# Expert rows u and v fetched by one 8 KB gather instead of two of 4 KB, with four tokens by 32 experts in a slot

## The edit

`u` and `v` are one table with rows of 8 KB, and one indirect DMA brings both halves of 128 experts' rows: four tokens by 32 experts in every slot, ring of eight slots of 8 KB a partition. Since a dot now needs the token's `h` on the 32 partitions of its experts, one-hot matmuls with 32 rows (`picks`) spread `h` into PSUM and ScalarE copies it to `hb`, for each block of slots with the same tokens (4, 12, 16 or 8 slots). Dots, GELU, weights, the 128x32 matrices (`masks` times weights, on VectorE) and sums are made for every four slots (a quad), and four slots are freed together once their sums are done. The order of the tiles is 0 to 4. The residual `x` enters the PSUM sums by an identity matmul. Queries of tiles 0 and 1 are computed each on its own, for 128 tokens instead of 256, so that their weights are loaded for each of the two tiles; the sub-keys come with those pieces (1.125 MB instead of 1 MB). Part B's front work is placed in the first 185 ticks, at an even rate.

```diff
-LEAD = 34
-ROW = 129
+QUAD = 4
+PIECE = 2304
 GROUPS_A = 2 * HEADS
-GROUPS_SAMPLE = GROUPS_A + HEADS
-GROUPS_LAST = GROUPS_SAMPLE + HEADS // 2
-GROUPS = GROUPS_LAST + HEADS
+GROUPS_LAST = 3 * HEADS
+GROUPS_SAMPLE = 4 * HEADS
+GROUPS = GROUPS_SAMPLE + HEADS // 2
 
 
 GATHERS = GROUPS * GROUP
 UNITS = GROUPS // 2
-TICKS = GATHERS + LEAD + GROUP
-
-RATE_FIRST, RATE_A, RATE_B = 2.0, 1.6, 1.3
-ATTENTION_COST, SELECT_COST = 1.2, 0.75
-
-
-NORM_TILES = (0, 1, 2, 3, 4, 0, 1, 2, 3, 4, 0, 1, 2, 4, 3)
+TICKS = GATHERS + 16
+
+FRONT_TICKS = 185
+ATTENTION_COST = 1.2
+
+
+NORM_TILES = (0, 1, 2, 3, 4) * 3
...
+def slots_of_tile(t):
+
+    n = units_of_tile(t)
+    parts = [n[:1], n[1:]] if t == 0 else [n]
+    return [(t, u, i, c) for us in parts for i in range(8) for u in us for c in range(QUAD)]
+
+
+SLOTS = [s for t in range(TILES) for s in slots_of_tile(t)]
+LAST_SLOT = [max(s for s, x in enumerate(SLOTS) if x[0] == t) for t in range(TILES)]
+BLOCKS = [s for s in range(GATHERS) if s == 0 or (SLOTS[s][0], SLOTS[s][2]) != (SLOTS[s - 1][0], SLOTS[s - 1][2])]
...
+        uv_ring = sb("uv_ring", [P, RING, 2 * D])
+        hb_23 = sb("hb_23", [P, 2, D])
+        hb = [qx[:, 0:D], qx[:, D:2 * D], hb_23[:, 0, :], hb_23[:, 1, :]]
+        picks = sb("picks", [P, 8, P])
+        masks = sb("masks", [P, 8, 32])
...
         @block.gpsimd
         def _(pool):
-            def copy_indices(g):
-
-                pool.wait_ge(selected, select_number[g] + 1)
-                if g >= 2:
-                    for i in range(RING):
-                        pool.wait_ge(u_landed[i], 16 * ((g - 1) * GROUP // RING))
-                nc.gpsimd.tensor_copy(idx_u[:, g % 2, :], experts[:, g * GROUP:g * GROUP + GROUP]).then_inc(
-                    idx_copied, 1)
-                pool.wait_ge(idx_copied, g + 1)
-
-            def gather_u(i):
-                g, j = divmod(i, GROUP)
-                if j == 0:
-                    copy_indices(g)
-                if i >= RING:
-                    pool.wait_ge(u_free, i - RING + 1)
+            for s, (t, n, i, c) in enumerate(SLOTS):
+                if s >= RING and c == 0:
+                    pool.wait_ge(quad_free, (s - RING) // QUAD + 1)
+                if SLOTS.index((t, n, 0, 0)) == s:
+                    used(pool, ("turned", n))
+                column = UNIT * (n - units_of_tile(t)[0]) + QUAD * i + c
                 nc.gpsimd.indirect_dma_start(
-                    u_ring[:, i % RING, :], None, peer_u,
-                    bass.IndirectOffsetOnAxis(idx_u[:, g % 2, j:j + 1], 0)).then_inc(u_landed[i % RING], 16)
-
-            def gather_v(i):
-                n, j = divmod(i, UNIT)
-                if j == 0:
-                    used(pool, ("places_t", n))
-                if i >= RING:
-                    pool.wait_ge(v_free, (i - RING) // 4 + 1)
-                nc.gpsimd.indirect_dma_start(
-                    v_ring[:, i % RING, :], None, peer_v,
-                    bass.IndirectOffsetOnAxis(idx_v[:, n % 2, j:j + 1], 0)).then_inc(v_landed[i % RING], 16)
-
-            for tick in range(GATHERS + LEAD):
-                if tick < GATHERS:
-                    gather_u(tick)
-                if tick >= LEAD:
-                    gather_v(tick - LEAD)
+                    uv_ring[:, s % RING, :], None, peer_uv,
+                    bass.IndirectOffsetOnAxis(idx_t[:, t % 2, column:column + 1], 0)).then_inc(
+                        uv_landed[s % RING], 16)
...
+                elif kind == "base":
+
+                    t = item[1]
+                    if t >= 2:
+                        pe.wait_ge(collected, t - 1)
+                    used(pe, ("wout", part_of(t), 3, t))
+                    for half in range(2):
+                        for low in range(0, ROWS[t], 32):
+                            mm = nc.tensor.matmul(summed[t % 2][half][low:low + 32, :], ident[:, low:low + 32],
+                                                  x_of(t)[:, 512 * half:512 * half + 512], start=True, stop=False)
+                    mm.then_inc(based, 1)
+                elif kind == "hb":
+
+                    b = item[1]
+                    t, _n, i, _c = SLOTS[BLOCKS[b]]
+                    if b == 0:
+                        pe.wait_ge(const_loaded, 16 * 3)
+                    pe.wait_ge(normed, 5 + t + 1)
+                    for half in range(2):
+                        for c in range(QUAD):
+                            job = ("hb", b, half, c)
+                            ps = take_bank(job)
+                            low = 32 * c
+                            done(nc.tensor.matmul(ps[:], picks[low:low + 32, i, :],
+                                                  h2_of(t)[low:low + 32, 512 * half:512 * half + 512],
+                                                  start=True, stop=True), job)
...
-            def expert_sums(n, i):
-
-                t = tile_of_unit(n)
-                mine = units_of_tile(t)
-                k = COLLECTED.index(t)
-                if n == mine[0] and i == 0 and k >= 2:
-                    pe.wait_ge(collected, k - 1)
-                if i == 0:
-                    used(pe, ("spread", n))
-                q = 8 * n + i
+            def expert_sums(q):
+
+                t = SLOTS[QUAD * q][0]
                 strips = 4 if t < 4 else 2
-                for c in range(4):
-                    pe.wait_ge(v_landed[(4 * q + c) % RING], 16 * ((4 * q + c) // RING + 1))
+                pe.wait_ge(weights_ready, q + 1)
                 for half in range(2):
-                    for c in range(4):
+                    for c in range(QUAD):
                         low = 32 * (c % strips)
-                        mm = nc.tensor.matmul(summed[sums_of(t)][half][low:low + 32, :],
-                                              spread[:, P * i + 32 * c:P * i + 32 * c + 32],
-                                              v_ring[:, (4 * q + c) % RING, 512 * half:512 * half + 512],
-                                              start=(n == mine[0] and i == 0 and c < strips),
-                                              stop=(n == mine[-1] and i == 7 and c >= 4 - strips))
-                mm.then_inc(v_free, 1)
+                        mm = nc.tensor.matmul(summed[t % 2][half][low:low + 32, :],
+                                              spread[:, q % 2, 32 * c:32 * c + 32],
+                                              uv_ring[:, (QUAD * q + c) % RING,
+                                                      D + 512 * half:D + 512 * half + 512],
+                                              start=False, stop=(QUAD * q + 3 == LAST_SLOT[t] and c >= QUAD - strips))
+                mm.then_inc(quad_free, 1)
 
             pe.wait_ge(const_loaded, 16)
             for item in before:
                 front(item)
             for tick in range(TICKS):
-                if tick >= LEAD + 3 and (tick - LEAD) % 4 == 3 and tick < GATHERS + LEAD:
-                    expert_sums(*divmod((tick - LEAD) // 4, 8))
+                if tick % QUAD == 1 and QUAD < tick <= GATHERS + 1:
+                    expert_sums(tick // QUAD - 1)
...
+                elif kind == "hb":
+                    b = item[1]
+                    if b == 0:
+                        act.wait_ge(based, 2)
+                        act.wait_ge(normed, 7)
+                    for half in range(2):
+                        for c in range(QUAD):
+                            job = ("hb", b, half, c)
+                            if b and half == 0:
+                                act.wait_ge(dots_done, BLOCKS[b] - QUAD + c + 1)
+                            full(act, job)
+                            copy_out(job, hb[c][:, 512 * half:512 * half + 512], bank_of(job)[:])
...
+            def gelu(q):
+                act.wait_ge(dots_done, QUAD * q + QUAD)
+                nc.scalar.activation(dots_sb[:, q % 2, :], dots_sb[:, q % 2, :], ACT.Gelu).then_inc(gelu_ready, 1)
 
             act.wait_ge(const_loaded, 16)
             for item in before:
                 front(item)
             for tick in range(TICKS):
-                if tick and tick % GROUP == 0 and tick <= GATHERS:
-                    gelu(tick // GROUP - 1)
+                if tick and tick % QUAD == 0 and tick <= GATHERS:
+                    gelu(tick // QUAD - 1)
...
-            def dot(i):
-                g, j = divmod(i, GROUP)
-                dve.wait_ge(u_landed[i % RING], 16 * (i // RING + 1))
-                u = u_ring[:, i % RING, :]
-                nc.vector.scalar_tensor_tensor(u, u, 1.0, group_h(g), ALU.mult, ALU.mult,
-                                               accum_out=dots_sb[:, g % 2, j:j + 1]).then_inc(u_free, 1)
-
-            def weigh(g):
-
-                dve.wait_ge(gelu_ready, g + 1)
-                n, half = divmod(g, 2)
-                if half == 0 and n >= 2:
-                    full(dve, ("spread", n - 2))
```

(131 more changed lines are left out.)

163 lines of the change are left out of this document (63 added, 100 removed).

## What the kernel has to compute

```python
x = x + merge_out(ya, yb, ga, gb, w_a_out, w_b_out, w_out)
x = x + peer_ffn(rms_norm(x, g_ffn), w_pq, sub_keys, u, v)
...
def peer_ffn(h, w_pq, sub_keys, u, v):
    q = jnp.einsum('nd,dk->nk', x, w_pq).reshape(n, PEER_HEADS, 2, PEER_HALF)
    s = jnp.einsum('nhpd,hpkd->nhpk', q, sub_keys, preferred_element_type=jnp.float32)
    s_top, i_top = lax.top_k(s, PEER_TOPK)
    ...
    def block(args):
        xb, eb, gb = args
        a = jnp.einsum('nd,ned->ne', xb, jnp.take(u, eb, axis=0))
        act = jax.nn.gelu(a, approximate=False) * gb
        return jnp.einsum('ne,ned->nd', act, jnp.take(v, eb, axis=0))
```

## Where the time went without the edit

| | value |
|---|---|
| time, median of 3 runs | 2101.87 us (2098.01 to 2102.99) |
| time of the profiled execution | 2101.3 us |
| its span | 2099.5 us |
| PE busy | 1304.6 us, 62% |
| DVE busy | 1178.1 us, 56% |
| ACT busy | 317.9 us, 15% |
| POOL busy | 1297.5 us, 62% |
| DMA, whole span | 689.08 MB, mean 328 GB/s |

### Its profile

The page is one execution under the profiler, slowest core; times in us unless marked ns, Lnnn a source line. Parts: engine busy times, 40 slices in busy tenths (PEclk is TensorE's granted clock), DMA queues, the critical chain, the costliest instruction groups (busy, mean ns, idle before and its releaser), DMA issues.

```text
span 2099.5 us, 19020 instructions
## 1 busy us (share of the span) xinstructions
PE 1304.6 (62%) x6151; PEld 717.4 (34%) x6151; DVE 1178.1 (56%) x3221; ACT 317.9 (15%) x795; POOL 1297.5 (62%) x1192
## 2 busy tenths in 40 slices
PE   7999998778799987777565454223334554233334
PEld 6777886545455544454232221000001111000000
DVE  3222139757667666557799999544445444444430
ACT  2234011212232321102112111000000000000000
POOL 0000005668876767667776778777777777777763
PEclk9798999889899989889678676655555677566555
DMA  5132348889999989999999999999999999999997
GB/s 196 59 126 81 129 148 310 295 315 382 394 359 362 376 343 410 392 397 371 382 393 372 330 370 352 316 380 394 391 378 386 376 383 368 369 394 361 384 355 249
DMA packets 183522, 689.08 MB, mean 328 GB/s; under 512 B 21472, under 2 KB 22624, under 8 KB 177920
## 3 DMA queue, kind: packets, MB, share of 16 engines
q0 software_dynamic: 165888, 604.05, 76.4%
q1 hardware_dynamic: 15168, 81.23, 10.5%
q10 hardware_dynamic: 2368, 2.58, 0.3%
HBM read 682.84 MB, written 5.00 MB: 328 GB/s over the span
## 4 chain that ended last, share of the span: by engine, by line
POOL 33%; PE 23%; DVE 20%; issue 13%; DMA 10%; ACT 1%; POOLq 0%; ACTq 0%; SPq 0%; DVEq 0%
POOL v_ring L639 17%; POOL u_ring L629 15%; DVE u_ring L1401 7%; DMA v_ring<-in_peer_v,idx_v 6%; PE bank L687 4%; PE bank L752 4%; PE summed L907 3%; DMA u_ring<-in_peer_u,idx_u 3%; PE bank L757 2%; PE bank L778 1%; PE bank L766 1%; PE bank L879 1%; DVE onehot L1382 1%; DVE onehot L1385 1%; DVE picked L1388 1%
## 5 line engine op out<-in xcount | busy, mean ns | idle before, releaser
L907 PE MATMUL summed<-v_ring,spread 128*32 128x512 f32 x2304 | 472.3, 881 | 662.9 <-DMA v_ring<-in_peer_v,idx_v 662.9
L639 POOL DMA_INDIRECT v_ring<-in_peer_v,idx_v x576 | 658.9, 1144 | 250.3 <-issue 163.2
L629 POOL DMA_INDIRECT u_ring<-in_peer_u,idx_u x576 | 625.2, 1085 | 219.4 <-issue 153.1
L1401 DVE SCALAR_TENSOR_TENSOR u_ring<-u_ring,kk 128x1024 f32<-128x1024 f32 x320 | 389.4, 1224 | 375.6 <-DMA u_ring<-in_peer_u,idx_u 375.6
L907 PEld LDWEIGHTS summed<-v_ring,spread 128*32 128x32 f32 x2304 | 97.3, 141 | 956.6 <-issue 956.1
L1401 DVE SCALAR_TENSOR_TENSOR u_ring<-u_ring,h_A 128x1024 f32<-128x1024 f32 x256 | 306.9, 1218 | 54.9 <-DMA u_ring<-in_peer_u,idx_u 54.9
L619 POOL CAST idx_u<-experts 128x16 uint32<-128x16 f32 x36 | 13.2, 367 | 315.5 <-DVE gates L1394 315.4
L687 PE MATMUL bank<-w_ring,hT_B 128*128 128x256 f32 (+1 forms) x432 | 110.5, 415 | 14.8 <-DMA w_ring<-in_w_proj 5.2
L1104 ACT ACTIVATE dots_sb<-dots_sb 128x16 f32<-128x16 f32 x36 | 7.8, 216 | 676.6 <-DVE u_ring L1401 676.5
L687 PEld LDWEIGHTS bank<-w_ring,hT_B 128*128 128x128 f32 (+1 forms) x432 | 79.7, 190 | 40.2 <-issue 17.0
L752 PE MATMUL bank<-hT_B,w_ring 128*128 128x320 f32 x256 | 80.8, 473 | 9.2 <-DMA w_ring<-in_w_merge 9.2
(11 more groups left out here) (185 smaller groups left out, 1571.4 us busy)
## 6 DMA issues: line engine op xcount, KB each, us to landing
w_ring<-in_w_merge SPq DMA_DIRECT2D x32, 768.0 KB, 5.5
w_ring<-in_w_proj SPq DMA_DIRECT2D x18, 1024.0 KB, 6.6
w_ring<-in_w_pq SPq DMA_DIRECT2D x14, 1024.0 KB, 8.4
u_ring<-in_peer_u,idx_u POOLq DMA_INDIRECT x576, 6.3
v_ring<-in_peer_v,idx_v POOLq DMA_INDIRECT x576, 6.4
w_ring<-in_w_out SPq DMA_DIRECT2D x6, 1024.0 KB, 5.9
v_ring<-in_x_prompt SPq DMA_DIRECT2D x4, 512.0 KB, 5.0
qx<-in_x_prompt SPq DMA_DIRECT2D x4, 512.0 KB, 7.3
```

Source lines behind the costliest of these rows:

```text
L629: nc.gpsimd.indirect_dma_start(u_ring[:, i % RING, :], None, peer_u, bass.IndirectOffsetOnAxis(idx_u[:, g % 2, j:j + 1], 0)).then_inc(u_la ...
L639: nc.gpsimd.indirect_dma_start(v_ring[:, i % RING, :], None, peer_v, bass.IndirectOffsetOnAxis(idx_v[:, n % 2, j:j + 1], 0)).then_inc(v_la ...
L907: mm = nc.tensor.matmul(summed[sums_of(t)][half][low:low + 32, :], spread[:, P * i + 32 * c:P * i + 32 * c + 32], v_ring[:, (4 * q + c) % ...
L1401: nc.vector.scalar_tensor_tensor(u, u, 1.0, group_h(g), ALU.mult, ALU.mult, accum_out=dots_sb[:, g % 2, j:j + 1]).then_inc(u_free, 1)
```

## Expected

The prediction took DMA, 97% to 99% busy, to bound the kernel where the change acts. It summed 2,102 - 30 (longer packets) + 24 (weights) + 30 (front ticks) = 2,126 us, range 2,010 to 2,240.

## Timing with the edit

Run time went up by 17.1%.

The changed kernel takes 2457.8 us (median of 10 runs, 2443.62 to 2475.31) against 2101.93 us: a ratio of 1.171, 95% interval 1.166 to 1.177, so 356 us more. The forecast was 2,126 us. (The first gather of the kernel before starts at 316.3 us, not at about 445 as said above, and that of the changed kernel at 331.6.)

The account below looks back on a forecast made before the run.

Parts of the forecast that it names:

- The loop against the transfer: Quad reuse: about 9 us plus a DMA latency before its slots refill, against 11.1 us in which the other quad lands.
- fits barely: Late, with idle engines, the about 9 us plus a DMA latency just fits in the 11.1 us.
- Its five terms: Before refill: last dot 1.2 us, next slot and dot 4.0, GELU and weights 0.5, sums 3.3, an issue 1.1.
- plus a DMA latency: Added to the about 9 us before a quad's slots refill; given no number.
- the forecast's 2.78 us a slot: Gathers: 576 slots of 1.05 MB at 377 GB/s take 2.78 us each, 1,602 us.
- The front stage: 185 front ticks (514 us) get 6% longer, +30 us, from in-order waits on DVE or PE and spreading h.
- Spreading h: Early, PE also spreads h, about 4 us in each 16 slots of 44 us.
- GpSimd is not what ends the wait where DMA is 99% busy: Dropping half the indirect DMAs, about 1.1 us of GpSimd each, is worth nothing by itself.
- No sign that length pays: Gather packets: fewer, longer ones may help, but queue rates of 23.5 and 23.0 GB/s an engine show none; 2% allowed, -30 us.
- The forecast's way to the other side: Gathers: per-packet and per-gather cost is real, slots take 2.6 us, DMA stays full, about 2,020 us; faster by over 0.3%: 0.40.
- The weights loaded again: Weights for the separate queries of tiles 0 and 1 add about 9 MB, 24 us.

## Afterwards

### Why the prediction was wrong

**The main cause.** The kernel before fetched a `v` row 34 ticks after its `u` row, when its weights were nearly ready; the merged gather brings both at once, and a slot of the merged ring is held from its gather through its dot, GELU, weights and sums. Only two groups of four slots (quads) fit in the ring, so the gathers starve: GpSimd waited 1,306.9 us for sums, and the DMA share fell from 0.97 to 0.73 early and from 0.99 to 0.84 later. With the sums reading a fixed tile and a slot freed by its dot, all instructions and bytes kept, the kernel took 2205.3 instead of 2457.8 us: 252 of the 356 us lost. With nothing changed but an order on VectorE, the weights ahead of the next quad's first dot, the time from a quad's last dot to its refill (the loop) fell by about 2 us in the mean and the kernel's time by 65 us.

**The loop against the transfer: right mechanism, wrong size, and the failing step.** The prediction set a loop of about 9 us plus a DMA latency against 11.1 us in which the other quad lands, and concluded that it "fits barely" when the engines are idle, so it put the late stage at nothing. Its five terms add up to 10.1 us, 9.0 without the last, the issue. That was about right: the loop up to the issue has a median of 9.6 us behind the front stage. What was written but never given a number was "plus a DMA latency". The page of the kernel before had one, from issue to landing, for gathers of 4 KB:

```profile
u_ring<-in_peer_u,idx_u POOLq DMA_INDIRECT x576, 6.3
```

In the changed kernel the first refilled slot had its dot 6.3 us (median) after its issue, 5.8 in the stretch shown. So about 16 us pass from the last dot of a quad to the first dot of its refill. Without a gap in the transfers that time may hold five slots, the four of the other quad and the refilled one: 12.5 us at 421 GB/s, 13.9 at the forecast's 2.78 us a slot. It did not fit, and with the forecast's own 9.0 and the 6.3 us of that line, 15.3 us, it would not have fitted either. Behind the front stage a quad took 12.9 us, and 10.8 with the sums out of the loop. Late, that cost 196 us (rest of the kernel 1,254 against 1,058 us), where the prediction had nothing.

**The front stage: priced at 30 us, the largest error of any stage.** This is the time from the first gather to the first query of part B. A tick is one entry of the fixed schedule, with one slot gathered. The prediction assumed 2.78 us a tick and 6% more. The kernel before needed 672 us for 213 ticks there, 3.15 us a tick; the changed one 861 us for 190, 4.53 us a tick. That is 189 us more for 23 ticks fewer. The sums in the loop are 47 us of it, and spreading h another 64 with the sums out (56 with them in); with both taken away the front still took 750 us for its 190 ticks, and these 78 us stay open. Part B's front work is packed into fewer ticks, queries are computed twice as often and GELU four times as often; which of these makes the rest was not measured apart. The windows of the front, kernel before first, then the changed one, show where to look (columns: length, busy PE, PEld, DVE, ACT, POOL, clock, DMA share, GB/s):

```profile
316.00:988.00 672.00, 544.89 (x2679) 331.11 (x2677) 458.97 (x1307) 154.95 (x375) 467.30 (x412) 0.89 0.96 362
332.00:1192.00 860.00, 688.74 (x3292) 403.99 (x3290) 453.52 (x1348) 293.36 (x597) 208.33 (x192) 0.85 0.74 290
```

TensorE's matmuls are busy 144 us more, and the stage is 188 us longer: their share is 0.81 before and 0.80 after, and 0.79 (590 of 750 us) with sums and spreading out, though 0.75 with the spreading alone out and 0.83 with the sums alone out. So TensorE's added work may set part of the pace of the front; no run varied it alone.

**Spreading h** was seen ("about 4 us in each 16 slots") but not priced by itself. Leaving out 47 of the 48 spreadings took off 79 us, and about 86 us when the sums were out too. In the front it is twice what was said: there are 19 spreadings in the 190 ticks, one in 10, since the first tile's tokens change every four slots, and their matmuls are busy 93 us, 4.9 each.

**"GpSimd is not what ends the wait where DMA is 99% busy": wrong.** In the kernel before, from 1,700 to 2,000 us, GpSimd's 214 gathers with their index copies (234 us) and the gaps of 0.3 us between them filled the whole 300 us; it waited for no slot. From the first gather to the end it waited 143 of 1,783 us. The DMA engines were counted 99% busy at 376 GB/s, yet the same engines with one 8 KB gather a slot moved 421 GB/s. With the sums out of the loop and the gather split again into two of 4 KB, the rate fell to 396 GB/s, GpSimd was full again, and the time went from 2205.3 to 2279.2 us.

**"No sign that length pays", allowed 2%: too small.** With sums and spreading out of the way, 422 against 375 GB/s, 12%, was measured for the merged gather; whether by its longer packets or by half as many issues of GpSimd is not settled, though GpSimd's full time speaks for the issues. Nothing of it reached the result, since the starved ring held the rate at 324 to 354 GB/s. The forecast's way to the other side, 2.6 us a slot with full DMA, was reached in the late stage (1.05 MB at 421 GB/s is 2.49 us), but only in kernels without the loop.

**The weights loaded again:** 9 MB and 24 us were expected; the weight queue moved 92.37 against 81.23 MB, 11 MB, or 30 us at 377 GB/s. With sums and spreading both out the kernel is 18 us above the one before, so the term is covered by other gains there and cannot be seen alone.

That the kernel gets slower, and by which mechanism, was foreseen; how much was not (24 us forecast, 356 measured). Two steps failed: the latency left out of the loop, so that the late stage was put at nothing, and the front stage at 30 us, of which 189 were measured.

### What to carry to other kernels

Before merging two rings, follow a slot from its dot over every further reader, in program order, to its next issue, and add the time from issue to landing. Compare that with the time in which the other slots and the refilled one transfer; here about 16 us stood against 12.5. A reader that needs its data late, like the sums here, holds the whole slot once the data come together with those of an early reader. The kernel before fetched them 34 ticks later and its GpSimd waited 143 us; the merged one waited 1,306.9 us for sums. Ways out are a ring of its own for the late reader, a longer ring, or a shorter way from the first reader to the last. Of these only the last was tried (the weights ahead of the next dot, 65 us). And before an engine is called idle enough, add up its busy time and the gaps between its instructions: GpSimd's 62% over the span hid a stage in which it had no free time.

### What the runs showed of the hardware

- A DMA share of 0.99 does not mean that the engines can move no more: the gather queue moved 112.45 MB in 98.9% of 16 x 300 us in the kernel before, 23.7 GB/s an engine, and 125.70 MB in 100.8% with 8 KB rows and the loop cut (the sums read a fixed tile and a slot is freed by its dot), 26.0 GB/s. That is not the row length alone: with two gathers of 4 KB a slot and the loop cut, the same 4 KB rows gave 118.04 MB in 100.5%, 24.5 GB/s an engine. The lines, kernel before first, then 8 KB rows, then 4 KB rows, both with the loop cut:

```profile
q0 software_dynamic: 30883, 112.45, 98.9%
```

```profile
q0 software_dynamic: 17260, 125.70, 100.8%
```

```profile
q0 software_dynamic: 32416, 118.04, 100.5%
```

- With the loop cut, the rate with 8 KB rows stands at 421 to 422 GB/s for 300 to 400 us. The Trainium skill, "DMA: Bandwidth & Descriptors", section "Measured (HBM→SBUF, 128 partitions, SWDGE, issued from GpSimd)", has 425 GB/s for transfers of 16 MB, and the trace agrees, with gathers of 1 MB in flight together. The section "Where 436 GB/s comes from" says that about 358 GB/s on the HBM side binds such transfers, while the section first named says that its figures are for a single core with the other core of the pair idle, and that each gets about 358 when both stream. This kernel runs on one core; its 422 GB/s, and the 377 of the kernel before, are above 358, and the measurement decides.
- An indirect DMA of 128 rows costs GpSimd the same for rows of 4 and of 8 KB: medians of 937 and 938 ns for `u` gathers of 4 KB and for gathers of 8 KB (973 ns for the `v` gathers of the kernel before), with 0.30 us between two.
- GELU every four slots went with 63 loads of ScalarE's function table at that line instead of 22, 1,283 ns each. The Trainium skill, "ScalarE: Activation LUTs", section "What ACT_TABLE_LOAD costs", gives the same 1,283 ns. What these loads cost the front stage was not tried apart.
